# A two-layer encoder trunk: head 0 prepared earlier, modulation blocks moved, the input affine shared by two engines

## The chip, the cores and the metric

The kernel runs on one NeuronCore of one Trainium2 chip. Five engines work from queues of their own: PE (TensorE, matrix products), DVE (VectorE), ACT (ScalarE), POOL (GpSimd) and SP (SyncE, which here only issues DMAs). They meet through semaphores: an instruction waits until a counter has reached a value, and everything behind it in the same queue waits too. The metric is the device time of one execution in microseconds (us); lower is better.

## The reference

Two post-norm layers work on x of 512 tokens by 1024 columns, all in float32. For each layer:

```python
mod = c_act @ w_ada[l] + b_ada[l]                 # 6144 columns
sh_a, sc_a, g_a, sh_m, sc_m, g_m = split(mod, 6)  # 1024 columns each
h = x * (1 + sc_a) + sh_a
proj = h @ w_in[l]                # dilated heads A, low-rank heads B, grouped heads C
y = concat(mixer_A(proj), mixer_B(proj), mixer_C(proj)) @ w_o[l]
x = layer_norm(ALPHA * x + (1 + g_a) * y, ln1_g[l], ln1_b[l])
h = x * (1 + sc_m) + sh_m
y = square(relu(h @ w1[l])) @ w2[l]
x = layer_norm(ALPHA * x + (1 + g_m) * y, ln2_g[l], ln2_b[l])
```

The mixers have 8 heads of kind C (2 key/value heads), 4 of kind A (a band of position biases is added) and 4 of kind B (queries and keys come from compressed vectors cq and ckv through `mla_w_uq` and `mla_w_ukv`, and a part of them is rotated).

## The kernel before, in words

Every product is made exact to about float32 by three products of rounded parts: hi by hi, lo by hi and hi by lo (`three`, L1560 to L1562). So each weight tile (a slab, 128 rows by up to 512 columns) is loaded by SP (L378) into a ring of 8 slots, rounded by ACT into `slab_hi` (`split`, L630), and DVE subtracts to get `slab_lo` (L1014). A slab's slot is loaded again only when PE has used it.

A layer goes through these stages on PE: projections with `w_in` (slabs 0 to 47; the last eight make A's queries and keys, job "aqk"); transposes of C's queries and keys ("tc", L1699, and "tk", L1708) ahead of "aqk", and of ckv ("tkv", L1726) behind it; the up-projections "uq" (B's queries, 36 products), "uk" (B's keys, 12) and "bv" (B's values, 24); the attention; the output projection in two halves ("wo0", slabs 48 to 55, and "wo1", slabs 56 to 63); then the MLP. Slabs 48 to 55 are loaded while "aqk" runs. Orders are written out by hand in each engine's program; what each stage waits for is counted in `evac_act`, `evac_dve` and `bank_ready`.

The attention is a loop of 64 units (16 heads of 4 query tiles) and 8 steps of tail. In a step PE makes the scores of unit s, transposes the probabilities of unit s-3 (L1788) and multiplies those of older units with the values; DVE takes the row maximum (L1212) and the lo part of the transposed probabilities (L1225); ACT takes the exponential (L844); POOL inverts the sum (L558) and scales the probabilities (L559). Ahead of the loop head 0's key and query parts are made: `k_hi` and `q_hi` on ACT (L823, L828), then `k_lo` and the other half of `q_hi` on DVE (L1186, L1193). The buffers of these parts lie over those of cq and ckv, so they can be written only when "uq" is done.

The modulation of layer 0 that is needed later is made in blocks of 512 columns (`ada`, L970): 8 DVE instructions sum the rows of `w_ada`, weighted by c, and a product with ones sums over the partitions. SP loads each block in two halves of 1 MB, between slabs, as `ADA_LOADS` says (block halves by slab). Blocks 0 and 1 are the gate g_a: `gates_job` (L1674) spreads it over the partitions ahead of "tc". Blocks 2 to 5 are sh_m and sc_m: `mods_job` makes them as columns (`mod_cols`, L1523, four products of one column for a block) between "bv" and the first score. A DMA of a later block waits in SP's queue until DVE has used the earlier one.

In layer 1 the gain and shift of the previous layer's norm must still be applied to x. POOL does it in 16 pieces of 512 columns (`affine_part`, L510 and L513), one behind each of the units 8 to 23; for these units DVE inverts the sum (L1219).

## Time and profile before

| what | value |
|---|---|
| median of 3 runs | 1385.57 us (1385.53 to 1386.32) |
| the profiled execution | 1386.18 us, span of its instructions 1384.4 us |
| busy: PE, DVE, ACT, POOL | 95%, 71%, 44%, 24% of the span |
| mean granted TensorE clock | 0.987 of full speed |
| DMA | 164.55 MB, 119 GB/s |

A timeline row gives start, length, engine, line, operation, operands and count; in brackets, how long the engine was idle ahead of it and who released it. The recorded ends of PE's products are modelled and overlap the next start, so its speed is read from start to start. A windows row gives a stretch, its length, each engine's busy time with its instruction count, the granted TensorE clock and the DMA.

### The profile page before, as it was taken

How to read it: one execution, taken by the hardware profiler on the slowest of the kernel's cores; microseconds unless marked ns; L12 is line 12 of the kernel's file. 1: busy time of each engine (PE TensorE's matmuls, PEld its weight loads, DVE VectorE, ACT ScalarE, POOL GpSimd, SP SyncE). 2: the span in 40 equal slices, each digit the busy share in tenths (PEclk: the TensorE clock that was granted, in tenths of full speed). 3: DMA queues.
4: the chain of work that ended last, by engine and by line, in shares of the span. 5: the costliest groups of instructions: out<-in, count | busy, mean ns of one | idle time of the engine just before them, and what ended most of it. 6: DMA issues, size and time to landing. Idle time of an engine off the chain costs nothing.

```text
span 1384.4 us, 19976 instructions
## 1 busy us (share of the span) xinstructions
PE 1317.2 (95%) x6888; PEld 1114.0 (80%) x6888; DVE 982.1 (71%) x1673; ACT 602.7 (44%) x1258; POOL 327.1 (24%) x427
## 2 busy tenths in 40 slices
PE   4899889999999999999999998899999999999995
PEld 2899777788978888888879987678898788888884
DVE  6668889975797778767773747998478565544677
ACT  0447379961631322222236557798163232222321
POOL 0013056641300010001020505966040100001005
PEclk9999999999999999999999998999999999999998
DMA  8863700003356545653324340000236223333332
GB/s 294 297 212 111 236 28 1 28 10 117 116 187 219 189 144 185 220 193 110 99 73 134 104 134 3 1 28 1 91 100 227 92 92 99 99 94 95 98 100 91
DMA packets 88166, 164.55 MB, mean 119 GB/s; under 512 B 8024, under 2 KB 18648, under 8 KB 88080
## 3 DMA queue, kind: packets, MB, share of 16 engines
q1 hardware_dynamic: 87408, 161.08, 35.6%
q10 hardware_dynamic: 672, 2.36, 0.5%
q8 instruction: 50, 0.82, 0.2%
q14 instruction: 36, 0.29, 0.1%
HBM read 159.21 MB, written 4.19 MB: 118 GB/s over the span
## 4 chain that ended last, share of the span: by engine, by line
PE 68%; DVE 15%; POOL 4%; ACT 4%; DMA 4%; issue 3%; SPq 0%; POOLq 0%; ACTq 0%; DVEq 0%
PE bank L1560 21%; PE bank L1562 21%; PE bank L1561 21%; DVE ada_sum L970 3%; PE bank L1788 2%; DVE pt_lo L1225 1%; DVE smax L1212 1%; PE bank L1591 1%; POOL prob L559 1%; DVE h_lo L1335 1%; DVE sqr L1333 1%; DMA ada_w<-in_w_ada 1%; ACT pt_hi L853 1%; DMA slab_raw<-in_w 1%; DVE q_hi L1193 1%
## 5 line engine op out<-in xcount | busy, mean ns | idle before, releaser
L1560 PE MATMUL bank<-hT_hi,slab_hi 128*128 128x512 f32 (+1 forms) x640 | 235.9, 369 | 0.0
L1562 PE MATMUL bank<-hT_hi,slab_lo 128*128 128x512 f32 (+1 forms) x640 | 235.4, 368 | 0.0
L1561 PE MATMUL bank<-hT_lo,slab_hi 128*128 128x512 f32 (+1 forms) x640 | 235.4, 368 | 0.0
L1327 DVE TENSOR_TENSOR slab_lo<-slab_raw,slab_hi 128x512 fp32r<-128x512 f32 x240 | 166.6, 741 | 88.5 <-ACT slab_hi L912 66.1
L1560 PE MATMUL bank<-slab_hi,h_hi 128*128 128x512 f32 x512 | 200.5, 392 | 2.1 <-DVE slab_lo L1327 2.1
L1562 PE MATMUL bank<-slab_hi,h_lo 128*128 128x512 f32 x512 | 199.3, 389 | 0.0
L1561 PE MATMUL bank<-slab_lo,h_hi 128*128 128x512 f32 x512 | 199.3, 389 | 0.0
L1560 PE MATMUL bank<-slab_hi,hT_hi 128*128 128x384 f32 (+3 forms) x448 | 152.9, 341 | 5.0 <-issue 1.8
L1014 DVE TENSOR_TENSOR slab_lo<-slab_raw,slab_hi 128x512 fp32r<-128x512 f32 (+3 forms) x144 | 81.2, 587 | 99.2 <-ACT slab_hi L630 99.0
L1562 PE MATMUL bank<-slab_hi,hT_lo 128*128 128x384 f32 (+3 forms) x448 | 151.2, 337 | 0.0
L1561 PE MATMUL bank<-slab_lo,hT_hi 128*128 128x384 f32 (+3 forms) x448 | 151.2, 337 | 0.0
L1561 PEld LDWEIGHTS bank<-hT_lo,slab_hi 128*128 128x128 f32 x640 | 120.7, 189 | 20.0
L1562 PEld LDWEIGHTS bank<-hT_hi,slab_lo 128*128 128x128 f32 x640 | 120.6, 188 | 20.0
L1560 PEld LDWEIGHTS bank<-hT_hi,slab_hi 128*128 128x128 f32 x640 | 120.6, 189 | 19.8
L970 DVE SCALAR_TENSOR_TENSOR ada_sum<-ada_w,c_col,ada_sum 128x512 f32<-128x512 f32 x168 | 128.0, 762 | 7.7 <-DMA ada_w<-in_w_ada 1.8
L630 ACT ACTIVATE slab_hi<-slab_raw 128x512 fp32r<-128x512 f32 (+3 forms) x144 | 75.0, 548 | 115.7 <-DMA slab_raw<-in_w_o 69.5
L1560 PEld LDWEIGHTS bank<-slab_hi,h_hi 128*128 128x128 f32 x512 | 96.1, 188 | 24.3 <-issue 4.5
L1562 PEld LDWEIGHTS bank<-slab_hi,h_lo 128*128 128x128 f32 x512 | 96.1, 188 | 20.2
L1561 PEld LDWEIGHTS bank<-slab_lo,h_hi 128*128 128x128 f32 x512 | 96.1, 188 | 19.9 <-issue 0.2
L1360 DVE TENSOR_TENSOR acc<-bank,acc 128x512 f32<-128x512 f32 x96 | 59.5, 682 | 63.7 <-PE bank L1562 63.7
L558 POOL TENSOR_TENSOR smax<-smax,mone 128x1 f32<-128x1 f32 x112 | 66.7, 596 | 160.9 <-ACT prob L844 160.7
L1560 PEld LDWEIGHTS bank<-slab_hi,hT_hi 128*128 128x128 f32 x448 | 84.6, 189 | 12.7 <-issue 4.3
(203 smaller groups left out, 2471.4 us busy)
## 6 DMA issues: line engine op xcount, KB each, us to landing
slab_raw<-in_w SPq DMA_DIRECT2D x256, 256.0 KB, 2.8
ada_w<-in_w_ada SPq DMA_DIRECT2D x48, 1024.0 KB, 6.4
slab_raw<-in_w_in SPq DMA_DIRECT2D x48, 192.0 KB, 5.2
slab_raw<-in_w_o SPq DMA_DIRECT2D x32, 256.0 KB, 2.6
slab_raw<-in_w_in SPq DMA_DIRECT2D x16, 256.0 KB, 2.6
band<-bias_rows SPq DMA_DIRECT2D x8, 448.0 KB, 3.4
slab_raw<-in_w_in SPq DMA_DIRECT2D x16, 144.0 KB, 3.5
X<-in_x SPq DMA_DIRECT2D x1, 2048.0 KB, 9.9
```

The source lines that it names most:

```text
L558: after(step(pool.tensor_tensor(smax[:, u % 4, 2:3], smax[:, u % 4, 1:2], mone[:, 0:1], ALU.pow)))
L559: pool.tensor_scalar(p, p, smax[:, u % 4, 2:3], 1.0, ALU.mult, ALU.mult).then_inc(normed, 1)
L630: act.activation(slab_hi[:, slot, 0:width], slab_raw[:, slot, 0:width], ACT.Copy).then_inc(slab_hi_done, 1)
L853: act.activation(pt_hi[:, half % 2, :, (u % 2) * P:(u % 2) * P + P], t_bank(u)[:, :].rearrange("p (k q) -> p k q", k=TT), ACT.Copy).then_i ...
L970: return dve.scalar_tensor_tensor(out=dst, in0=ada_w[:, k // 4, k % 4, :], scalar=c_col[:, 1, k:k + 1], in1=ada_b[:, :] if k == 0 else dst ...
L1014: dve.tensor_tensor(slab_lo[:, slot, 0:width], slab_raw[:, slot, 0:width], f32(slab_hi[:, slot, 0:width]), ALU.subtract).then_inc(slab_lo_ ...
L1327: dve.tensor_tensor(slab_lo[:, slot, :], slab_raw[:, slot, :], f32(slab_hi[:, slot, :]), ALU.subtract).then_inc(slab_lo_done, 1)
L1360: dve.tensor_tensor(dst, set_[t][:, :], dst, ALU.add).then_inc(evac_dve, 1)
L1560: pe.matmul(dst, a_hi, w_hi, start=first, stop=False)
L1561: pe.matmul(dst, a_hi, w_lo, start=False, stop=False)
L1562: return pe.matmul(dst, a_lo, w_hi, start=False, stop=last)
L1788: ins = pe.transpose(t_bank(u)[:, k * P:(k + 1) * P], prob[:, u % 4, k * P:(k + 1) * P], ident[:, :])
```

## The change

Nothing in the arithmetic changes. Seven things move:

- SP's loads of modulation blocks: none stands between slabs 48 and 55 any more; block 3 comes ahead of slab 48, blocks 4 and 5 only after the bands of A's last heads and between the first slabs of "wo1". The blocks change their columns (`ADA_COLS`): first sh_m and sc_m, the gate last.
- DVE sums blocks 2 and 3 ahead of "uq" and blocks 4 and 5 (16 instructions) behind the attention.
- `gates_job` goes from ahead of "tc" into "wo0", behind its seventh slab; `mods_job` goes from ahead of the first score into the four steps behind the last score.
- ACT prepares `k_hi` and `q_hi` of head 0 as soon as "uq" is done, ahead of the evacuations of "uk" and "bv". For that `k_hi`, `k_lo` and `q_lo` change places in memory.
- "bv" writes other banks (6, 7, 4, 5 in place of 0 to 3); its third and fourth tile wait for ACT's evacuation of "uk". The first score no longer waits for the evacuation of "bv"; the first transpose does.
- the four DVE instructions that rotate B's queries (`qB<-tmp`) go into the first four steps of the attention.
- layer 1's affine: POOL does tiles 0 and 1 only, one piece behind every sixth unit from unit 5 to unit 47; DVE does tiles 2 and 3 in "wo0".

On SP in layer 0, from slabs 40 to 47 (`in_w_in`) on; the slabs of `in_w_o` are 48 to 55, and `ada_w` with `ada_b` is a block's half. Before:

```order
L378 DMA slab_raw<-in_w_in 128x512 x8
L378 DMA slab_raw<-in_w_o 128x512 x3
L359 DMA ada_w<-in_w_ada 128x4x512
L361 DMA ada_b<-in_b_ada 1x512
L378 DMA slab_raw<-in_w_o 128x512
L359 DMA ada_w<-in_w_ada 128x4x512
L378 DMA slab_raw<-in_w_o 128x512
L359 DMA ada_w<-in_w_ada 128x4x512
L361 DMA ada_b<-in_b_ada 1x512
L378 DMA slab_raw<-in_w_o 128x512
```

And in the changed kernel:

```order
L383 DMA slab_raw<-in_w_in 128x512 x8
L364 DMA ada_w<-in_w_ada 128x4x512
L366 DMA ada_b<-in_b_ada 1x512
L364 DMA ada_w<-in_w_ada 128x4x512
L383 DMA slab_raw<-in_w_o 128x512 x8
```

Eight slabs now stand together; one block's two halves stand ahead of them.

On ACT, from the evacuation of "uq" (`qB`) to the first exponential of layer 0 (`prob`); `kB` is "uk", `vB` is "bv". Before:

```order
L799 ACTIVATE qB<-bank 64x512
L634 ACTIVATE qB<-bank 64x512
L630 ACTIVATE slab_hi<-slab_raw 128x512 x2
L806 ACTIVATE kB<-bank 64x512
L634 ACTIVATE kB<-bank 64x512
L806 ACTIVATE kB<-bank 64x512
L634 ACTIVATE kB<-bank 64x512
L634 ACTIVATE vB<-bank 128x256 x4
L823 ACTIVATE k_hi<-kC 64x512 x2
L828 ACTIVATE q_hi<-qC 64x512
L634 ACTIVATE mods<-bank 128x8 x2
L844 ACTIVATE prob,smax<-bank,smax 128x512
```

In the changed kernel:

```order
L818 ACTIVATE qB<-bank 64x512
L653 ACTIVATE qB<-bank 64x512
L830 ACTIVATE k_hi<-kC 64x512 x2
L835 ACTIVATE q_hi<-qC 64x512
L844 ACTIVATE kB<-bank 64x512
L653 ACTIVATE kB<-bank 64x512
L844 ACTIVATE kB<-bank 64x512
L653 ACTIVATE kB<-bank 64x512
L653 ACTIVATE vB<-bank 128x256 x4
L859 ACTIVATE prob,smax<-bank,smax 128x512
```

Head 0's three instructions went ahead of eight evacuations, and the two of `mods` left this place.

On DVE, at the same place of layer 0, from the products for the rotation (`tmp`) to the first steps of the attention (`smax`). Before:

```order
L1164 TENSOR_TENSOR tmp<-bank,ropeT 128x512 x2
L1168 TENSOR_TENSOR qB<-tmp 32x512 x4
L1014 TENSOR_TENSOR slab_lo<-slab_raw,slab_hi 128x512
L970 SCALAR_TENSOR_TENSOR ada_sum<-ada_w,c_col,ada_sum 128x512 x3
L1014 TENSOR_TENSOR slab_lo<-slab_raw,slab_hi 128x512
L970 SCALAR_TENSOR_TENSOR ada_sum<-ada_w,c_col,ada_sum 128x512 x3
L1186 TENSOR_TENSOR k_lo<-kC,k_hi 64x512 x2
L1193 TENSOR_TENSOR q_hi<-qC,q_hi 64x512
L1212 TENSOR_REDUCE smax<-bank 128x1 x2
L1193 TENSOR_TENSOR q_hi<-qC,q_hi 64x512
L1212 TENSOR_REDUCE smax<-bank 128x1 x2
```

In the changed kernel:

```order
L1183 TENSOR_TENSOR tmp<-bank,ropeT 128x512 x2
L1206 TENSOR_TENSOR k_lo<-kC,k_hi 64x512 x2
L1213 TENSOR_TENSOR q_hi<-qC,q_hi 64x512
L1232 TENSOR_REDUCE smax<-bank 128x1
L1190 TENSOR_TENSOR qB<-tmp 32x512
L1232 TENSOR_REDUCE smax<-bank 128x1
L1190 TENSOR_TENSOR qB<-tmp 32x512
L1213 TENSOR_TENSOR q_hi<-qC,q_hi 64x512
L1232 TENSOR_REDUCE smax<-bank 128x1
L1190 TENSOR_TENSOR qB<-tmp 32x512
L1232 TENSOR_REDUCE smax<-bank 128x1
L1190 TENSOR_TENSOR qB<-tmp 32x512
```

Between `tmp` and `k_lo` nothing is left; the four rotations stand between the first row maxima.

The diff, cut to its core:

```diff
-ADA_LOADS = {7: [0], 8: [1], 13: [2], 17: [3], 24: [4], 26: [5], 50: [6], 51: [7], 52: [8], 53: [9], 54: [10],
-             55: [11]}
+ADA_LOADS = {7: [0], 8: [1], 13: [2], 17: [3], 24: [4], 26: [5], 47: [6, 7], 55: [8, 9], 56: [10], 57: [11]}
+ADA_COLS = [6, 7, 8, 9, 4, 5]
...
-AFFINE_FROM = 8
+AFFINE_FROM, AFFINE_EACH = 5, 6
...
-    return l > 0 and AFFINE_FROM <= u < AFFINE_FROM + 4 * TT
+    n, off = divmod(u - AFFINE_FROM, AFFINE_EACH)
+    return l > 0 and off == 0 and 0 <= n < 2 * TT
...
+        SETS = {"lnp": LOW, "lnq": LOW, "ad0": bank[:2], "adm": [bank[1]],
+                "bv": [bank[i] for i in (6, 7, 4, 5)], "wo0": ODD, "wo1": EVEN, "lnr": ODD, "lns": ODD, "w1": EVEN}
...
-                        sp.wait_ge(ada_half, 2 * (LAST_AT if l else GATES_AT))
+                        sp.wait_ge(ada_half, 2 * (LAST_AT if l else AHEAD + 4))
...
+                        if l == 0:
+                            sp.wait_ge(maxed, 48)
+                            ada_loads()
+                        if l > 0:
+                            wait_apart(sp, head_ready, l * NH + 13)
+                            for j in range(2):
+                                sp.dma_start(lnxrow[:, j, :], t_in["ln_rows"][l, j:j + 1, :].broadcast_to([P, D])
+                                             ).then_inc(lnx_in, 16)
...
                     if affine_unit(l, u):
-                        n = u - AFFINE_FROM
-                        affine_part(n // 4, n % 4, lnx_g, lnx_b)
+                        n = (u - AFFINE_FROM) // AFFINE_EACH
+                        affine_part(n // 4, n % 4, lnx_g, lnx_b, 2)
...
+                act.wait_ge(bank_ready, l * B_LAYER + ready_before("uq") + 4)
+                act.wait_ge(evac_act, a_at(l, "uk"))
+                prepare_k(0)
+                prepare_q(0)
...
                 act.wait_ge(evac_act, a_at(l, "adm"))
-                prepare_k(0)
-                prepare_q(0)
-                if l == 0:
-                    mods_evac()
-                act.wait_ge(evac_act, a_at(l, "wo0"))
...
+                    if l == 0 and s == UNITS + 5:
+                        mods_evac()
...
                 for i in range(56, 64):
                     split(i, 512)
+                    if l == 0 and i == 60:
+                        gates_evac()
...
+                def rope_of_q(h):
+                    if h == 0:
+                        dve.wait_ge(evac_dve, l * D_LAYER + d_before("uk"))
...
+                    if s < 4:
+                        rope_of_q(s)
...
+                def affine_of_x(t, j):
+                    xs = X[:, t, 512 * j:512 * j + 512]
+                    step(dve.tensor_tensor(xs, xs, lnxrow[:, 0, 512 * j:512 * j + 512], ALU.mult))
+                    settle()
+                    step(dve.tensor_tensor(xs, xs, lnxrow[:, 1, 512 * j:512 * j + 512], ALU.add))
+                if l == 0:
+                    for k in range(8):
+                        ada(4, k)
                 for k in range(8):
+                    if l == 0 and k in (1, 2):
+                        for n in range(4 * k - 4, 4 * k):
+                            ada(5, n)
                     split(56 + k, 512)
+                    if l > 0 and k < 4:
+                        dve.wait_ge(lnx_in, 64)
+                        affine_of_x(2 + k // 2, k % 2)
...
+                def mods_job(b):
+                    pe.wait_ge(exped, UNITS - 2)
+                    pe.wait_ge(ada_half, 2 * (AHEAD + b) + 2)
+                    mod_cols(banks(JOB["adm"])[0], ada_sum[:, b, :], 4 * b)
...
+                pe.wait_ge(evac_act, a_at(l, "uq"))
                 for t in range(TT):
-                    bank_free("bv", t)
+                    if t >= 2:
+                        pe.wait_ge(evac_act, a_at(l, "uk") + t - 1)
...
-                if l == 0:
-                    mods_job()
-                pe.wait_ge(evac_act, a_at(l, "wo0"))
+                pe.wait_ge(evac_act, a_at(l, "uk"))
                 pe.wait_ge(evac_dve, l * D_LAYER + d_before("wo0"))
...
+                    elif l == 0 and s < UNITS + 4:
+                        mods_job(s - UNITS)
+                    if s == T_LAG:
+                        pe.wait_ge(evac_act, a_at(l, "adm"))
...
+                        if l == 0 and k == 6:
+                            pe.wait_ge(evac_act, a_at(l, "ad0"))
+                            gates_job()
```

## Rows read from the trace of the kernel before

**Rows 1.** PE's waits: line waited for, us in total, times, longest
```profile
PE bank L1560 <- ACT qkA L634: 4.5, 1, 4.5
PE bank L1775 <- DVE q_hi L1193: 3.9, 1, 3.9
```

**Rows 2.** Windows of both layers
```profile
126.95:128.67 1.72, 1.72 (x7) 0.71 (x6) 0.00 (x0) 1.52 (x5) 0.00 (x0) 1.00 0.63 180
153.95:164.80 10.85, 6.34 (x25) 5.04 (x24) 8.81 (x14) 6.08 (x12) 0.00 (x0) 0.69 0.88 288
182.20:187.46 5.26, 4.06 (x13) 2.54 (x13) 3.11 (x5) 2.59 (x6) 2.23 (x3) 0.73 0.28 110
297.38:304.48 7.10, 7.04 (x59) 6.51 (x58) 5.51 (x9) 4.67 (x10) 2.45 (x4) 1.00 0.01 2
304.48:326.20 21.72, 21.72 (x98) 17.99 (x97) 5.21 (x10) 4.38 (x7) 0.00 (x0) 1.00 0.27 85
797.10:837.40 40.30, 40.30 (x213) 34.41 (x210) 20.77 (x32) 23.51 (x45) 0.00 (x0) 1.00 0.36 113
841.42:850.40 8.98, 8.26 (x24) 5.87 (x25) 5.45 (x9) 5.87 (x15) 5.68 (x9) 0.50 0.00 0
```

**Rows 3.** SP's timeline in layer 0, at slab 53
```profile
156.83 0.51 SPq L378 DMA_DIRECT2D slab_raw<-in_w_o  x1
```

**Rows 4.** ACT's timeline in layer 0, the same slab
```profile
158.67 0.63 ACT L630 ACTIVATE slab_hi<-slab_raw 128x512 fp32r<-128x512 f32 x1 [4.90 <-DMA slab_raw<-in_w_o]
```

**Rows 5.** PE's timeline in both layers, and in layer 0's MLP (499.94)
```profile
182.20 0.80 PE L1775 MATMUL bank<-k_hi,q_hi 128*128 128x512 f32 x1 [0.33 <-ACT mods L634]
...
304.48 0.40 PE L1560 MATMUL bank<-slab_hi,hT_hi 128*128 128x512 f32 x1
...
499.94 1.84 PE L1523 MATMUL bank<-ones,ada_sum 128*128 128x1 f32 x16
501.64 0.49 PE L1560 MATMUL bank<-slab_hi,h_hi 128*128 128x512 f32 x1
...
841.42 0.77 PE L1775 MATMUL bank<-k_hi,q_hi 128*128 128x512 f32 x1 [3.90 <-DVE q_hi L1193]
...
968.56 0.40 PE L1560 MATMUL bank<-slab_hi,hT_hi 128*128 128x512 f32 x1
```

**Rows 6.** ACT's timeline in layer 1, ahead of the attention
```profile
835.29 0.60 ACT L634 ACTIVATE kB<-bank 64x512 f32<-64x512 f32 x1
...
837.97 1.27 ACT L823 ACTIVATE k_hi<-kC 64x512 fp32r<-64x512 f32 x2
839.26 0.63 ACT L828 ACTIVATE q_hi<-qC 64x512 fp32r<-64x512 f32 x1
```

**Rows 7.** DVE's timeline in layer 1, the same stretch
```profile
831.97 0.69 DVE L1164 TENSOR_TENSOR tmp<-bank,ropeT 128x512 f32<-128x512 f32 x1 [1.35 <-PE bank L1562]
832.69 2.78 DVE L1168 TENSOR_TENSOR qB<-tmp 32x512 f32<-32x512 f32 x4
...
840.60 0.68 DVE L1193 TENSOR_TENSOR q_hi<-qC,q_hi 64x512 fp32r<-64x512 f32 x1
```

**Rows 8.** POOL's timeline in layer 1's attention
```profile
844.96 1.22 POOL L559 TENSOR_SCALAR prob<-prob,smax 128x512 f32<-128x512 f32 x1
...
846.78 0.70 POOL L559 TENSOR_SCALAR prob<-prob,smax 128x512 f32<-128x512 f32 x1
...
857.86 1.73 POOL L510 TENSOR_TENSOR X<-X,lnx_g 128x512 f32<-128x512 f32 x1
```

**Rows 9.** ACT's timeline: the exponential of unit 30 in each layer
```profile
235.61 0.69 ACT L844 ACTIVATE prob<-bank,smax 128x512 f32<-128x512 f32 x1 [0.56 <-DVE smax L1212]
...
899.69 0.69 ACT L844 ACTIVATE prob<-bank,smax 128x512 f32<-128x512 f32 x1 [0.69 <-DVE smax L1212]
```

**Rows 10.** The page: DVE's sums of modulation blocks, and their DMAs
```profile
L970 DVE SCALAR_TENSOR_TENSOR ada_sum<-ada_w,c_col,ada_sum 128x512 f32<-128x512 f32 x168 | 128.0, 762 | 7.7 <-DMA ada_w<-in_w_ada 1.8
...
ada_w<-in_w_ada SPq DMA_DIRECT2D x48, 1024.0 KB, 6.4
```

More of the change, by code:

```diff
@@ L244, in trunk @@
         ODD = [bank[i] for i in (2, 3, 6, 7)]
-        SETS = {"lnp": LOW, "lnq": LOW, "ad0": LOW, "adm": [bank[7]], "wo0": ODD, "wo1": EVEN, "lnr": ODD, "lns": ODD, "w1": EVEN}
+        SETS = {"lnp": LOW, "lnq": LOW, "ad0": bank[:2], "adm": [bank[1]],
+                "bv": [bank[i] for i in (6, 7, 4, 5)], "wo0": ODD, "wo1": EVEN, "lnr": ODD, "lns": ODD, "w1": EVEN}
         def banks(job):
@@ L396, in _, with ada_loads @@
                                      ).then_inc(up_in, 16)
-                    for n in ADA_LOADS.get(i, ()) if l == 0 else ():
-                        sp.wait_ge(ada_half, 2 * AHEAD + n - 1)
-                        ada_load(l, slice(512 * (AHEAD + n // 2), 512 * (AHEAD + n // 2) + 512), n % 2)
+                    def ada_loads(i=i):
+                        for n in ADA_LOADS.get(i, ()):
+                            sp.wait_ge(ada_half, 2 * AHEAD + n - 1)
+                            col = 512 * ADA_COLS[n // 2]
+                            ada_load(0, slice(col, col + 512), n % 2)
+                    if l == 0 and i != 55:
+                        ada_loads()
                     if i == 55:
@@ L503, in _, with affine_part @@
             for l in range(DEPTH):
-                def affine_part(t, part, gain, shift):
+                def affine_part(t, part, gain, shift, ready=1):
                     j = part % 2
@@ L516, in affine_part @@
                     else:
-                        ins.then_inc(x_ready, 1)
+                        ins.then_inc(x_ready, ready)
                 def inv_sqrt(dst, src, n, out_sem):
@@ L795, in _ @@
                 ins.then_inc(evac_act, 1)
+                for k in range(6, 8):
+                    split(48 + k, 512)
                 for b in range(2):
@@ L800, in _ @@
                     evac(qB[0:64, 2 * b + 1, :], src[64:128, :], scale=SC_B)
-                for k in range(6, 8):
-                    split(48 + k, 512)
-                for b in range(2):
-                    act.wait_ge(bank_ready, l * B_LAYER + ready_before("uk") + b + 1)
-                    src = banks(JOB["uk"])[b]
-                    act.activation(kB[0:64, 2 * b, :], src[0:64, :], ACT.Copy)
-                    evac(kB[0:64, 2 * b + 1, :], src[64:128, :])
-                for t in range(TT):
-                    act.wait_ge(bank_ready, l * B_LAYER + ready_before("bv") + t + 1)
-                    evac(vB[:, t, :], banks(JOB["bv"])[t][:, 0:256])
                 def v_src(i):
@@ L828, in prepare_q @@
                     act.activation(q_hi[at, s, :], qs[at, :], ACT.Copy).then_inc(head_hi, 1)
-                act.wait_ge(evac_act, a_at(l, "adm"))
+                act.wait_ge(bank_ready, l * B_LAYER + ready_before("uq") + 4)
+                act.wait_ge(evac_act, a_at(l, "uk"))
                 prepare_k(0)
                 prepare_q(0)
-                if l == 0:
-                    mods_evac()
-                act.wait_ge(evac_act, a_at(l, "wo0"))
+                for b in range(2):
+                    act.wait_ge(bank_ready, l * B_LAYER + ready_before("uk") + b + 1)
+                    src = banks(JOB["uk"])[b]
+                    act.activation(kB[0:64, 2 * b, :], src[0:64, :], ACT.Copy)
+                    evac(kB[0:64, 2 * b + 1, :], src[64:128, :])
+                for t in range(TT):
+                    act.wait_ge(bank_ready, l * B_LAYER + ready_before("bv") + t + 1)
+                    evac(vB[:, t, :], banks(JOB["bv"])[t][:, 0:256])
+                act.wait_ge(evac_act, a_at(l, "adm"))
                 act.wait_ge(evac_dve, l * D_LAYER + d_before("wo0"))
@@ L1126, in _ @@
                     split(40 + k, 512)
+                if l == 0:
+                    for k in range(4):
+                        ada(2, k)
                 for b in range(2, 4):
@@ L1138, in _ @@
                     split(40 + k, 512)
+                if l == 0:
+                    for k in range(4, 8):
+                        ada(2, k)
                 dve.wait_ge(up_hi_done, l * 5 + 5)
@@ L1142, in _ @@
                                       ).then_inc(up_lo_done, 1)
-                def split_and_ada(k):
-                    split(48 + k, 512)
-                    if l == 0:
-                        for n in range(3 * k, 3 * k + 3):
-                            ada(3 + n // 8, n % 8)
                 if l == 0:
                     for k in range(8):
-                        ada(2, k)
+                        ada(3, k)
                 for k in range(4):
-                    split_and_ada(k)
+                    split(48 + k, 512)
                 for b in range(2):
@@ L1159, in _ @@
                                              op0=ALU.mult, op1=ALU.subtract).then_inc(evac_dve, 1)
-                for k in range(4, 6):
-                    split_and_ada(k)
+                for k in range(4, 8):
+                    split(48 + k, 512)
                 for b in range(2):
@@ L1298, in norm_exit @@
                         ht_low(job, k, l_next)
-                dve.wait_ge(evac_act, a_at(l, "wo0"))
+                dve.wait_ge(evac_act, a_at(l, "ad0"))
                 step(dve.tensor_tensor(aff[:, 1, 1, :], colpack[:, 8:16], mods[:, 24:32], ALU.mult))
```

33 lines of the change are left out of this document (12 added, 21 removed), and 4 rows, old and new, of the table JOBS.

## The prediction

> **What bounds the kernel now.** PE is busy for 95% of the span, so I read first what it waits for, then the stretches around these waits, and then the two layers side by side, since they run the same stages and only layer 0 carries the modulation blocks. Of PE's waits two lie where the change works: 4.5 us for `qkA` in layer 0 and 3.9 us for `q_hi` in layer 1 [rows 1]. They cost more than their length, because the clock falls with them: the granted clock is 0.69 around the first, 0.73 when layer 0's attention starts and 0.50 when layer 1's starts, where 1.00 is 2.4 GHz and 0.50 is 1.2 GHz; away from such waits it is 1.00 [rows 2]. The first wait comes from SP's queue: a slab of `w_o` is issued at 156.83, just behind a modulation load, ACT waits 4.90 us for it [rows 3, 4], and the evacuation of `qkA` stands behind it in ACT's queue. The second is a chain: ACT starts `k_hi` only at 837.97, behind its evacuations, and DVE ends `q_hi` at 841.28 [rows 6, 7]. Everything later hangs on PE, so I count PE's time from mark to mark.
>
> **Layer 0 up to the first score.** The gate's products leave PE at 126.95, so "tc" can start there. From "tc" to the end of "bv" layer 1 takes 40.30 us, all of it busy at clock 1.00 [rows 2]; the work is the same in both layers. So layer 0's "bv" should end at 126.95 + 40.30 = 167.25, if nothing in it waits. Three things could. SP: block 3's second half is issued when DVE has summed the rest of block 2, near 139; the slabs behind it land with it, near 146. "aqk" starts near 130 and uses a slab in some 2.7 us, as "wo0" does (21.72 for eight [rows 2]); so slab 53 can be issued when PE has used slab 45, near 147, and lands by 150; ACT needs it by 152.4, when "aqk" ends. DVE: it has 16 of the sums (0.79 apart, busy 0.762 [rows 10]) in this stretch in place of 32, ends them near 149, and `ckvT_lo` is due near 155. The chain of head 0: in layer 1's times "uq" is done at 831.97 [rows 7]; `k_hi` and `q_hi` then take 1.27 + 0.63 from there, and DVE's last half starts 1.34 us behind the start of ACT's `q_hi` and takes 0.68, as it does now (839.26, 840.60) [rows 6, 7]. That makes the head ready at 831.97 + 1.27 + 1.34 + 0.68 = 835.26, 2 us before "bv" ends at 837.40. "uk" is evacuated 1.9 us later than now; two of its evacuations of 0.60 [rows 6] free the bank for "bv"'s third tile near 835.1, 0.8 us ahead of PE, and the fourth near 836.3, 0.35 ahead. So the first score is due at 167.25 in place of 182.20 [rows 5]: -14.95 us. In this sum are the 4.5 us wait, its clock, the gate's 1.72 and the whole stretch of one-column products.
>
> **What layer 0 pays back later.** The gate's products cost their 1.72 us [rows 2] inside "wo0", where PE does not wait today: +1.72. The four one-column blocks cost 1.70 for two (499.94 to 501.64), so 3.4 for four [rows 5]; the tail of the attention has no room for them, since PE is busy for 7.04 of its 7.10 us [rows 2]: +3.4. DVE's 16 sums behind the attention take 16 x 0.79 = 12.6 us in a "wo0" of 21.72 us [rows 2] in which it otherwise subtracts eight slabs. I follow them from the start W of "wo0": block 4 from W+1.9 to W+8.2; its first half releases SP's next load at W+5.1, landed at W+11.5 with the page's 6.4 us [rows 10]; the other load at W+8.2, landed at W+14.6; between them DVE sums the first half (W+11.5 to W+14.7) and subtracts a slab, so block 5 ends near W+18.4. PE wants it behind the seventh slab, at 7/8 of 21.72, W+19.0. Cost nothing, with a margin of 0.6 us; the cover is "wo0" itself.
>
> **The start of the attention.** The scores now start at full clock, which saves some 0.6 us on the first; against that DVE takes one rotation, 0.70 us (2.78 for four [rows 7]), in each of the first four steps. DVE is busy for only 3.11 of the first 5.26 us [rows 2], so 2.15 us of 2.78 fit in. Bounds: -1.0 (the clock's gain alone) and +2.78 per layer; I take 0 against layer 0's attention of today, because the room in the row is near to what is added.
>
> A rule bears on this. POOL's first scaling of probabilities in layer 1 takes 1.22 us, a later one 0.70 [rows 8], and DVE's next `q_hi`, which reads two SBUF tensors, runs at the same time. The Trainium skill ("SBUF — State Buffer", section "SBUF: two separate sides") says that GpSimd and a VectorE instruction with two SBUF inputs share a port pair that one of them locks for its whole instruction. By it each rotation could hold up a scaling; that is a rival below. The sum here goes by the rows alone.
>
> **Layer 1.** The first score follows "bv" at 837.40 in place of 841.42 [rows 2, 5]: -4.02. Its attention then lasts from 841.42 to 968.56, 127.14 us, and layer 0's from 182.20 to 304.48, 122.28 [rows 5]. The 4.86 us between them are all there at unit 30: its exponential comes 53.41 us after the first score in layer 0 and 58.27 in layer 1 [rows 9]. They lie where the clock is 0.50 and where POOL's affine pieces of up to 1.73 us stand behind 16 units in a row [rows 2, 8]. Both causes go: no idle PE ahead, and eight single pieces with five free units between. 16 pieces in a row cost at most 4.86 / 16 = 0.3 us a unit, in units of 122.28 / 64 = 1.9 us, so POOL lacks little for keeping pace even then, and a single piece can be made good in the five free units behind it. Bounds: -4.86, and half of it if each of the eight remaining pieces still cost what one costs now; I take -4.86. The eight half-rows on DVE in "wo0" (16 instructions of some 0.7 us) lie in the 2 us that it waits between slabs there: nothing.
>
> **The sum.** -14.95 + 1.72 + 3.4 - 4.02 - 4.86 = -18.7 us. Against the profiled execution of 1386.18 us (span 1384.4, 1.8 outside) that is 1367.5; the median shown is 0.6 lower, so 1367 would do as well. Range of this case 1364.5 to 1370.5.
>
> **Rivals.**
> 1. The attention's start becomes bound by DVE: the four rotations cost all their 2.78 in both layers, 5.6 us: 1373.1. For it: once the loop runs, a delay never comes back (the 4.86 at unit 30 are still there at the end). Against: the 2.15 us of room.
> 2. The shared port: if each of the first four scalings takes 1.22 in place of 0.70, both layers lose 4 x 0.52 = 2.1: 4.2 us, 1371.7. For it: the first scaling already does [rows 8]. Against: the transposes lag three units behind, so a scaling has some slack.
> 3. Block 5 is late in "wo0": with loads of 10 us in place of 6.4 it ends at W+22.0 and PE waits 3.0: 1370.5. For it: 0.6 us of margin. Against: the other traffic there is slabs alone.
> 4. The `qkA` wait stays, because slab 53 is late behind block 3's load: 4.5 us, and 2.0 for the clock (6.34 us busy in a stretch of 0.69 [rows 2]): 1374.0. Against it the 2.4 us of margin.
> 5. Slower than before: the clock falls in the tail, where one-column products stand between transposes, and stays low through the output projection. 512 columns take 0.43 us at 1.2 GHz and 0.21 at 2.4, so a product loses 0.21; "wo0" and "wo1" have 192, so 41 us: 1408. It decides from 18.7 / 0.21 = 89 such products on. For it: the clock was low behind such products at 182.20 [rows 2]. Against: behind the two blocks in the MLP it was not [rows 5], and each low stretch I see ends within 9 us.
> 6. The waits move and nothing is won: another producer holds the first score where it is, 1386. Nothing in layer 1's 40.30 us without a wait speaks for it.
>
> **How the numbers follow.** The forecast 0.62; rival 1 0.10, rival 2 0.06, rival 3 0.08, rival 4 0.05, rival 5 0.03, rival 6 0.02, and 0.04 that more is won (the tail hides its products or both starts gain a microsecond: 1363). A change of 0.2%, 2.8 us, is about what a measurement of this kernel can tell from none. Faster by more: all but rivals 5 and 6, 0.95; within 0.2%: 0.02; slower: 0.03. The range takes in the forecast, the gain down to 1363 and rivals 1 to 4 up to 1374; what is left out is under 0.1.
>
> **What would show it.** Right: first score of layer 0 near 167 and no PE wait for `qkA`; first score of layer 1 straight behind "bv" at clock 1.00; both attentions equally long but for layer 0's 3.4; "wo0" of layer 0 1.7 us longer without a wait in it. Wrong: a PE wait for `ada_sum` in "wo0" (rival 3), first transposes later than 4.8 us after the first score (1 and 2), a granted clock under 1.00 in "wo0" (5), or an attention of layer 1 still 2 us longer than layer 0's (the affine).

## The result, and the profile after

The changed kernel takes 1375.11 us (median of 4 runs, 1374.85 to 1377.69) against 1385.55 for the kernel before on the same chip; the ratio is 0.993, with a 95% interval of 0.9918 to 0.9943. Run again later on another occasion it took 1374.86 against 1386.86, ratio 0.9914 (0.9901 to 0.9928). So it is faster by 0.7 to 0.9%; the forecast had 1.35%, 1367.5 us, with a range of 1364.5 to 1370.5 beside the sum and a wider one, with the rivals, up to 1374.0. Both end below what was measured.

PE's timeline of the changed kernel, with the rows that answer to [rows 5], some of the start of layer 0's attention (168.85 to 180.06), and the first transpose of X behind layer 0's output projection (338.68):

```profile
168.85 0.40 PE L1809 MATMUL bank<-k_hi,q_hi 128*128 128x512 f32 x1
...
171.16 0.50 PE L1809 MATMUL bank<-k_hi,q_hi 128*128 128x512 f32 x1 [0.76 <-ACT prob L859]
...
173.06 0.63 PE L1826 MATMUL bank<-ident,prob 128*128 128x128 f32 x4 [1.17 <-POOL prob L578]
...
178.73 0.63 PE L1826 MATMUL bank<-ident,prob 128*128 128x128 f32 x4 [0.38 <-DVE pt_lo L1247]
180.06 0.33 PE L1599 MATMUL bank<-pt_hi,v_hi 128*64 128x256 f32 x1 [0.70 <-DVE pt_lo L1247]
...
296.08 0.40 PE L1599 MATMUL bank<-slab_hi,hT_hi 128*128 128x512 f32 x1
...
338.68 0.27 PE L1630 MATMUL bank<-ident,X 128*128 128x128 f32 x1
...
831.32 0.40 PE L1809 MATMUL bank<-k_hi,q_hi 128*128 128x512 f32 x1
...
957.73 0.40 PE L1599 MATMUL bank<-slab_hi,hT_hi 128*128 128x512 f32 x1
```

Neither first score has a wait ahead of it any more, and there is none for `qkA`. From these rows and those of before, span against span (1384.4 to 1373.3 us):

| stretch of PE | before, us | after, us | difference | forecast |
|---|---|---|---|---|
| start to layer 0's first score | 182.20 | 168.85 | -13.35 | -14.95 |
| first score to unit 63's exponential | 116.50 | 118.58 | +2.08 | 0 |
| from there to "wo0" | 5.78 | 8.65 | +2.87 | +3.4 |
| "wo0" and "wo1" | 40.83 | 42.60 | +1.77 | +1.72 |
| to layer 1's first score | 496.11 | 492.64 | -3.47 | -4.02 |
| layer 1's attention | 127.14 | 126.41 | -0.73 | -4.86 |
| the rest | 415.84 | 415.57 | -0.27 | 0 |
| sum | | | -11.10 | -18.71 |

Unit 63's exponential of layer 0 on ACT, in the kernel before and in the changed one:

```profile
298.70 0.68 ACT L844 ACTIVATE prob<-bank,smax 128x512 f32<-128x512 f32 x1
```

```profile
287.43 0.67 ACT L859 ACTIVATE prob<-bank,smax 128x512 f32<-128x512 f32 x1
```

Three rows carry the miss of 7.6 us: the way to the first score (1.6), and the two attentions (2.1 and 4.1). DVE's timeline at the start of layer 0's attention, from its last work on head 0:

```profile
166.09 0.68 DVE L1213 TENSOR_TENSOR q_hi<-qC,q_hi 64x512 fp32r<-64x512 f32 x1
169.52 0.69 DVE L1232 TENSOR_REDUCE smax<-bank 128x1 f32<-128x512 f32 x1 [2.75 <-PE bank L1810]
170.24 0.68 DVE L1190 TENSOR_TENSOR qB<-tmp 32x512 f32<-32x512 f32 x1
170.94 0.69 DVE L1232 TENSOR_REDUCE smax<-bank 128x1 f32<-128x512 f32 x1
171.66 0.68 DVE L1190 TENSOR_TENSOR qB<-tmp 32x512 f32<-32x512 f32 x1
172.36 1.09 DVE L1213 TENSOR_TENSOR q_hi<-qC,q_hi 64x512 fp32r<-64x512 f32 x1
173.37 0.68 DVE L1232 TENSOR_REDUCE smax<-bank 128x1 f32<-128x512 f32 x1
174.08 1.11 DVE L1190 TENSOR_TENSOR qB<-tmp 32x512 f32<-32x512 f32 x1
175.20 0.69 DVE L1232 TENSOR_REDUCE smax<-bank 128x1 f32<-128x512 f32 x1
175.92 1.01 DVE L1190 TENSOR_TENSOR qB<-tmp 32x512 f32<-32x512 f32 x1
```

From the first maximum on DVE shows no wait up to 184; ahead of it stood 2.75 us of idle time, as long as the four rotations. Two of the rotations and a `q_hi` take 1.01 to 1.11 us in place of 0.68. They meet the scalings on POOL, of which the first is long as well:

```profile
171.82 1.09 POOL L578 TENSOR_SCALAR prob<-prob,smax 128x512 f32<-128x512 f32 x1
...
173.96 0.69 POOL L578 TENSOR_SCALAR prob<-prob,smax 128x512 f32<-128x512 f32 x1
...
175.69 0.69 POOL L578 TENSOR_SCALAR prob<-prob,smax 128x512 f32<-128x512 f32 x1
```

In each of these meetings the instruction that started second ends 0.54 to 0.57 us behind the other.

DVE's full queue is not new. Windows of the same stretch behind the first score, units 14 to 21, of the kernel before and then of the changed one at 196, with two more of the changed kernel, from the first score to unit 10 and "wo0" with "wo1" (stretch, length, busy time of PE, PEld, DVE, ACT and POOL, clock, DMA):

```profile
209.35:223.35 14.00, 13.70 (x97) 11.68 (x98) 13.47 (x22) 12.52 (x30) 10.15 (x17) 1.00 0.00 0
```

```profile
168.85:187.62 18.77, 15.19 (x87) 11.55 (x86) 17.23 (x26) 13.48 (x33) 12.67 (x20) 0.91 0.00 1
196.00:210.00 14.00, 13.76 (x99) 11.75 (x98) 13.47 (x23) 12.49 (x30) 10.16 (x17) 1.00 0.01 2
296.08:338.68 42.60, 42.60 (x187) 34.50 (x185) 30.87 (x49) 7.96 (x13) 3.79 (x8) 1.00 0.45 148
```

DVE was busy for 13.47 of 14.00 us in the kernel before too. That row could have been read before the forecast; it read the first 5.26 us alone [rows 2].

In layer 1 the affine loses time at two places, one of which is this, on POOL, DVE and PE (units 35 and 36):

```profile
900.35 1.29 POOL L529 TENSOR_TENSOR X<-X,lnx_g 128x512 f32<-128x512 f32 x1
```

```profile
900.43 1.76 DVE L1206 TENSOR_TENSOR k_lo<-qkA,k_hi 64x512 fp32r<-64x512 f32 x1 [0.25 <-ACT k_hi L830]
...
909.76 0.69 DVE L1206 TENSOR_TENSOR k_lo<-qkA,k_hi 64x512 fp32r<-64x512 f32 x1 [0.46 <-ACT k_hi L830]
```

```profile
858.10 0.33 PE L1599 MATMUL bank<-pt_hi,v_hi 128*64 128x256 f32 x1 [2.04 <-DVE pt_lo L1247]
...
903.46 0.33 PE L1599 MATMUL bank<-pt_hi,v_hi 128*64 128x256 f32 x1 [0.93 <-DVE pt_lo L1247]
```

`k_lo` beside a piece of the affine takes 1.76 us, one head later without it 0.69. It ends at 902.19, 0.55 behind the piece (901.64). The wait at 858.10 is the other place: piece at 854.17, `k_lo` at 854.30.

### The profile page after: what moved, and what is told of

It is laid out like the page before. It is cut to its first block, busy times and chain, and to the rows that moved or that the text cites. A ratio compares the mean times of both kernels' runs of the same rounds, so it can differ in the third digit from the quotient of the medians.

```text
span 1373.3 us, 19982 instructions
## 1 busy us (share of the span) xinstructions
PE 1308.6 (95%) x6888; PEld 1108.5 (81%) x6888; DVE 987.8 (72%) x1673; ACT 603.0 (44%) x1258; POOL 321.6 (23%) x427
## 4 chain that ended last, share of the span: by engine, by line
PE 67%; DVE 15%; DMA 6%; ACT 4%; issue 4%; POOL 2%; SPq 1%; POOLq 0%; DVEq 0%; ACTq 0%
PE bank L1599 21%; PE bank L1600 20%; PE bank L1601 20%; DVE ada_sum L989 3%; DMA ada_b<-in_b_ada 2%; DVE smax L1232 2%; DMA slab_raw<-in_w_in 2%; PE bank L1826 2%; DVE pt_lo L1247 2%; DMA slab_raw<-in_w 1%; ACT pt_hi L870 1%; PE bank L1630 1%; DVE q_hi L1213 1%; ACT k_hi L830 1%; DVE stats L1287 1%
## 5 line engine op out<-in xcount | busy, mean ns | idle before, releaser
L577 POOL TENSOR_TENSOR smax<-smax,mone 128x1 f32<-128x1 f32 x120 | 72.3, 602 | 137.8 <-ACT prob L859 137.6
L931 ACT ACTIVATE slab_hi<-slab_raw 128x512 fp32r<-128x512 f32 x56 | 35.3, 633 | 140.4 <-DMA slab_raw<-in_w 140.2
```

Source lines behind the costliest of these rows:

```text
L577: after(step(pool.tensor_tensor(smax[:, u % 4, 2:3], smax[:, u % 4, 1:2], mone[:, 0:1], ALU.pow)))
L931: act.activation(slab_hi[:, k, :], slab_raw[:, k, :], ACT.Copy).then_inc(slab_hi_done, 1)
```

## The experiments

Each kernel ran five rounds beside the kernel before; the times compare best as ratios to it. Theory A: the rotations fill DVE at the start, and cost 2.05 us in each layer. Theory B: a piece of the affine and DVE's `k_lo` exclude each other. The rivals stand in the expectations. The start of unit 10's and of unit 63's exponential behind the layer's first score (ACT's timeline) shows where an attention loses time. The rows are in the order of the sections below.

A profile is of one execution, and in some of them the granted clock fell to about 0.50 for a few us at a place where it stayed at 1.00 in others. So it did behind the first score of layer 0 in the rows "rotations at 8 to 24", "clashing beat" and "affine shared", behind that of layer 1 in "rotations in B", "rotations ahead" and "affine in A", and later in layer 1 in "clashing beat" and "changed, again". Set against those others, the marks there come 0.3 to 1.3 us late.

| kernel | median us | ratio to before | layer 0: unit 10, 63 | layer 1: unit 10, 63 |
|---|---|---|---|---|
| before | 1386.67 to 1387.08 | 1 | 16.72, 116.50 | 17.65, 121.37 |
| rotations at 8 to 24 | 1375.57 | 0.9923 (0.9910 to 0.9937) | 17.62, 119.78 | 16.54, 120.92 |
| affine, clear beat | 1373.17 | 0.9901 (0.9885 to 0.9916) | 18.77, 118.58 | 18.77, 120.13 |
| affine, clashing beat | 1377.80 | 0.9931 (0.9917 to 0.9944) | 20.04, 119.87 | 19.54, 123.56 |
| first two together | 1374.65 | 0.9912 (0.9898 to 0.9925) | 16.82, 118.92 | 16.53, 120.43 |
| changed, again | 1374.86 | 0.9914 (0.9901 to 0.9928) | 18.75, 118.53 | 18.75, 121.13 |
| rotations in B, clear beat | 1373.16 | 0.9902 (0.9887 to 0.9917) | 16.11, 117.99 | 16.54, 119.95 |
| the same, affine off POOL | 1374.50 | 0.9906 (0.9890 to 0.9921) | 16.12, 118.00 | 16.13, 118.01 |
| rotations ahead, clear beat | 1370.34 | 0.9882 (0.9867 to 0.9898) | 16.19, 115.98 | 16.50, 117.81 |
| the same, affine in A | 1368.65 | 0.9875 (0.9860 to 0.9890) | 16.17, 115.94 | 16.58, 116.88 |
| the same, affine shared | 1369.98 | 0.9876 (0.9861 to 0.9891) | 17.08, 116.85 | 16.16, 116.09 |
| changed, head 0 late | 1383.35 | 0.9981 (0.9972 to 0.9990) | 19.32, 119.15 | 19.34, 121.22 |

**The rotations later.**

```diff
+ROTATE_AT = (8, 16, 20, 24)
...
-                    if s < 4:
-                        rope_of_q(s)
...
+                    if s in ROTATE_AT:                # at the end of the step
+                        rope_of_q(ROTATE_AT.index(s))
```

> The changed kernel with one edit: DVE's four one-row-block rotations leave steps 0 to 3 of the attention and stand at steps 8, 16, 20 and 24, where DVE prepares no half of K. In the changed kernel unit 10's exponential starts 18.77 us behind the first score of layer 0 (168.85 to 187.62), in the kernel before 16.72 (182.20 to 198.92), and DVE has no gap from 169.52 to 182. Theory A, DVE's queue binds the start and the rotations are what fills it: the 2.05 us come back in each layer, and unit 10 is again at 16.7 or less behind the first score; 2 x 2.05 = 4.1, so 1375.1 - 4.1 = 1371.0 us, and up to 0.6 less in each layer since the clock is now full at the first scores (1369.8). Rival, POOL's scaling of the probabilities paces the start (PE waits 1.17 and 0.47 us for it there): then only the time by which the rotations stretch POOL's first scaling goes (1.09 against 0.69 us), 0.4 in each layer: 1374.3 us, and unit 10 stays near 18.4.

1375.57 us: neither. Unit 10 came at 16.54 in layer 1 as theory A says, but unit 63 at 120.92, where the changed kernel has 120.63: the 2.2 us were given back. In layer 0, with the clock at 0.66 from 171 to 176, unit 10 came at 17.62. Behind the rotations of steps 16, 20 and 24 PE now waits, in layer 0 for 0.90, 0.87 and 0.92 us. DVE's and PE's timelines around the one of step 16:

```profile
197.16 0.69 DVE L1246 TENSOR_TENSOR pt_lo<-bank,pt_hi 128x512 fp32r<-128x512 f32 x1
197.88 0.68 DVE L1191 TENSOR_TENSOR qB<-tmp 32x512 f32<-32x512 f32 x1
198.58 0.69 DVE L1233 TENSOR_REDUCE smax<-bank 128x1 f32<-128x512 f32 x1
199.30 0.69 DVE L1246 TENSOR_TENSOR pt_lo<-bank,pt_hi 128x512 fp32r<-128x512 f32 x1
```

```profile
200.05 0.33 PE L1600 MATMUL bank<-pt_hi,v_hi 128*64 128x256 f32 x1 [0.90 <-DVE pt_lo L1246]
```

The product waits for the `pt_lo` that the rotation and a maximum stood ahead of. DVE is full in the loop as well, not at its start alone.

**The affine's beat.**

```diff
-AFFINE_FROM, AFFINE_EACH = 5, 6
+AFFINE_FROM, AFFINE_EACH = 5, 4      # the clear beat; 7, 4 in the clashing one
```

> The changed kernel with one number edited: POOL's eight pieces of the affine in layer 1's attention follow units 5, 9, 13, ..., 33 (every fourth) in place of 5, 11, 17, ..., 47 (every sixth). In the changed kernel layer 1's attention loses 1.04 us against layer 0's at unit 13 and 1.04 more at unit 38. There a piece of 1.29 us on POOL lies beside DVE's low half of K, which reads two SBUF tensors and then takes 1.76 us in place of some 0.7. Theory B, the two engines exclude each other at SBUF and the beat of six brings two pieces upon a preparation of K: at every fourth unit behind step 2 of a head no piece meets one, both losses go, 1375.1 - 2.1 = 1373.0 us, and layer 1's exponentials stand as far behind the first score as layer 0's at every unit. Rival, POOL has too little room for a piece: with three free units between pieces in place of five it falls behind more, up to 0.3 us for each of eight pieces as the 16 pieces in a row did before: 1375.1 + 2.4 = 1377.5 us at most, and no gain.

> The changed kernel with one number edited: the eight pieces follow units 7, 11, 15, ..., 35, the same beat of four as in the run beside it, but a piece now always starts when DVE stands at the first step of a head, where it prepares the low half of a new K in four of the eight cases (steps 12, 28, 32 and 36). Theory B (shared SBUF access): four losses of 1.04 us in place of two, 1375.1 + 2.1 = 1377.2 us, and 4.2 us above the run with the clear beat; the four K preparations take 1.3 to 2.4 us beside the piece and 0.7 a half elsewhere. Rival (POOL's room): the same time as the run with the clear beat, since the load and the spacing are the same.

The medians are 4.6 us apart (4.2 expected) with the same number and spacing of pieces. DVE's timeline with the clashing beat, the preparations at steps 12, 28, 32, 36 and 40; only the last has no piece beside it:

```profile
855.13 2.34 DVE L1206 TENSOR_TENSOR k_lo<-kC,k_hi 64x512 fp32r<-64x512 f32 x2 [0.38 <-ACT k_hi L830]
885.61 1.77 DVE L1206 TENSOR_TENSOR k_lo<-qkA,k_hi 64x512 fp32r<-64x512 f32 x1 [0.23 <-ACT k_hi L830]
894.55 1.60 DVE L1206 TENSOR_TENSOR k_lo<-qkA,k_hi 64x512 fp32r<-64x512 f32 x1 [0.40 <-ACT k_hi L830]
903.44 1.75 DVE L1206 TENSOR_TENSOR k_lo<-qkA,k_hi 64x512 fp32r<-64x512 f32 x1 [0.25 <-ACT k_hi L830]
912.75 0.69 DVE L1206 TENSOR_TENSOR k_lo<-qkA,k_hi 64x512 fp32r<-64x512 f32 x1 [0.46 <-ACT k_hi L830]
```

Theory B holds for the clash: `k_lo` is long exactly where a piece stands beside it. In the profiles its price is less than the 4.6 us. Layer 1's attention is 3.43 us longer with the clashing beat (123.56 against 120.13), and 0.77 of that is there at unit 10, ahead of the first `k_lo` that meets a piece, where the clock was 0.72 from 840 to 846; some 2.7 us are left for the place. Another 1.29 us of the two profiles lie in layer 0, where both kernels run the same code and the clock differed.

The clear beat came within 0.2 us of its forecast partly by luck. The two steps of about 1 us are gone, but layer 1 still ends 1.55 us behind layer 0 (120.13, 118.58), in steps of 0.3 to 0.5 at the units 13, 18, 26 and 30, where no piece meets a `k_lo`. The attention is 0.50 us shorter than in the changed kernel (1.00 against its second profile), not 2.1. The rival is right in part.

**Both edits.** The rotations at steps 8 to 24 and the clear beat in one kernel.

> The changed kernel with both edits: rotations at steps 8, 16, 20, 24 and the affine pieces behind units 5, 9, ..., 33. By theories A and B together: 1375.1 - 4.1 - 2.1 = 1368.9 us, down to 1367.7 if the full clock at the first scores shows; both layers' attentions then run alike but for the tail of layer 0. By the two rivals: 1374.3 to 1376.7 us.

1374.65 us, in the range of the rivals: moving the rotations into the loop did not help here either. Layer 0, with the clock at full, has unit 10 at 16.82 and unit 63 at 118.92.

**The changed kernel again.**

> The changed kernel as it is, to have it on the same chip and beside the same runs of the kernel before as the three runs with it. Every theory expects what was measured: 0.993 of the time before, and both attentions with unit 10's exponential 18.77 us behind the first score.

As expected; its first score of layer 0 is at 167.63, 1.2 earlier than in the first profile, and its first transposes of x, ahead of anything that changed, are earlier by as much (43.83 against 45.08).

**The rotations in the heads of B.**

```diff
+ROTATE_AT = (42, 46, 50, 54)          # and AFFINE_EACH = 4
```

> The changed kernel with the pieces behind units 5, 9, ..., 33 and the four rotations at the ends of steps 42, 46, 50 and 54, each two steps ahead of the head of B that uses it. Theory A as first put (only the start is full) fell with the rotations at steps 8 to 24: the 2.2 us won at unit 10 were given back by unit 30, 0.8 us for each rotation. Theory C: DVE is full in all heads of C (busy 13.47 of 14.00 us from 196 to 210 of the changed kernel, PE waiting 0.7 to 1.2 us for `pt_lo` wherever DVE has one instruction more), and it has room only in the heads of B, where PE waits for nothing (16.00 of 16.00 us busy from 252 to 284, DVE 15.16 to 15.54). Then 2.05 us come back in each layer and stay: 4.1, and 0.5 for the affine's beat as measured: 4.6 below the changed kernel (1375.1 - 4.6 = 1370.5 us), attention of layer 0 125.2 and of layer 1 123.9 long. Rival, a rotation costs its 0.7 wherever it stands in the attention: 4.1 given back, 1374.6 us.

1373.16 us: theory C fell, and the rival came nearer. At unit 32 layer 0 is 2.65 us ahead of the changed kernel (57.32 against 59.97), at unit 63 only 0.6. With the run that has the rotations ahead of the attention (two sections below) as zero the four rotations cost 117.99 - 115.98 = 2.0 us here, 0.5 each. That DVE had 0.5 to 0.8 us idle in 16 was no room for 0.68 at a given place.

**The affine off POOL.** As that run, with all 16 instructions on DVE in "wo0"; the core of the diff:

```diff
-    return l > 0 and off == 0 and 0 <= n < 2 * TT
+    return False
...
-                    if l > 0 and k < 4:
-                        affine_of_x(2 + k // 2, k % 2)
+                    if l > 0:
+                        affine_of_x(k // 2, k % 2)
```

> As the run with the rotations in the heads of B, and all 16 instructions of the affine of layer 1's X on DVE between the slabs of the first output projection (two instructions behind each of the eight slabs, in place of two behind each of four): POOL has no piece in the attention, DVE no reciprocal for it. Theory B with POOL's own time: what layer 1 still loses against layer 0 with the clear beat (120.13 against 118.58 us at unit 63) goes, 1.5 us more: 1369.0 us, and both layers' exponentials stand alike. Rival: the four slabs that now carry two instructions of 0.7 more each make DVE late in the projection: 4 x 1.4 = 5.6 us at most there, 1376 us.

1374.50 us. Both theories are right, each about its stretch: the attentions are alike (118.00, 118.01), so what layer 1 loses comes from POOL's pieces and their reciprocals; and from "wo0" to the last product it takes 403.45 us in place of 400.62. The first wait in that stretch, for X behind the projection, is 2.15 us, and 1.07 in the run before; behind it the granted clock is 0.61 from 997 to 1001, where it was 1.00 in the run before.

**The rotations ahead of the attention.**

```diff
+                for h in range(4):
+                    rope_of_q(h)
                 prepare_k(0)
                 prepare_q(0)
...
-                    if s < 4:
-                        rope_of_q(s)
```

> The changed kernel with the pieces behind units 5, 9, ..., 33, and the rotations put back where they were before the change, on DVE ahead of head 0's `k_lo`; the rest of the early preparation stays. In the changed kernel DVE is idle for 2.75 us between its last half of `q_hi` (166.09 + 0.68) and the first maximum (169.52), so 2.78 us of rotations delay the first score by 0.7 at most, against 2.05 us won behind it (unit 10 at 16.7 or less): by theory C 1.35 in each layer and 0.5 for the beat, 3.2 below the changed kernel: 1371.9 us. Rival, the early head needs the rotations away: the chain of head 0 is late by all of 2.78 in each layer, 1375.1 + 2 x (2.78 - 2.05) - 0.5 = 1376.1 us.

1370.34 us, better than theory C had it. DVE's timeline in layer 0:

```profile
163.93 2.78 DVE L1190 TENSOR_TENSOR qB<-tmp 32x512 f32<-32x512 f32 x4
166.74 1.40 DVE L1206 TENSOR_TENSOR k_lo<-kC,k_hi 64x512 fp32r<-64x512 f32 x2
168.07 0.68 DVE L1213 TENSOR_TENSOR q_hi<-qC,q_hi 64x512 fp32r<-64x512 f32 x1
169.63 1.29 DVE L1234 TENSOR_REDUCE smax<-bank 128x1 f32<-128x512 f32 x2 [0.88 <-PE bank L1810]
171.90 0.69 DVE L1213 TENSOR_TENSOR q_hi<-qC,q_hi 64x512 fp32r<-64x512 f32 x1 [0.98 <-ACT q_hi L835]
...
174.34 0.42 DVE L1263 TENSOR_TENSOR v_lo<-vC,v_hi 128x256 fp32r<-128x256 f32 x1 [0.56 <-ACT v_hi L889]
```

Windows from the first score, 5.26 us as in [rows 2] and up to unit 10:

```profile
168.89:174.15 5.26, 3.19 (x14) 2.00 (x14) 3.18 (x5) 3.40 (x9) 2.65 (x4) 1.00 0.00 0
168.89:185.08 16.19, 13.44 (x85) 10.59 (x86) 13.21 (x22) 13.21 (x33) 12.39 (x20) 1.00 0.01 2
```

Head 0 is ready at 168.75, and the first score starts at 168.89 with no wait recorded; from the first transposes of x to it this profile takes 123.67 us, the changed kernel 123.77. So in layer 0 the same four instructions cost nothing that shows here, 118.58 - 115.98 = 2.60 us at the attention's start, 118.92 - 115.98 = 2.94 at steps 8 to 24 and 2.0 in the heads of B.

The median falls by less than the attentions do: by 2.83 us from the clear beat to this run, while the two attentions are 2.60 and 2.32 shorter. In these two profiles the first score stands at 166.38 and at 168.89. Of the 2.51 between them 1.46 lie ahead of the first transposes of x; for the other 1.05 no cause is shown.

**Where the affine costs least.** The rotations ahead, and the pieces behind units 25 to 53; then six of the pieces on POOL behind units 33 to 53 and the rest on DVE.

```diff
+AFFINE_FROM, AFFINE_EACH = 25, 4
```

> As the run with the rotations ahead, with one number edited: the eight pieces follow units 25, 29, ..., 53 in place of 5, 9, ..., 33. There layer 1 loses 1.83 us against layer 0 between the units 6 and 30 (0.42 at unit 6, 0.77 at 13, 1.11 at 18, 1.41 at 26, 1.78 at 30) and 0.05 from there to unit 63. Theory D: POOL has no time to spare among the heads of C, where a unit lasts 1.76 us and a piece adds 1.29 to POOL's own 1.30, and some among the heads of A, where a unit lasts 1.95; the six pieces behind unit 32 then cost nothing and the two ahead some 0.35 each: 1.83 - 0.7 = 1.1 us less, 1370.3 - 1.1 = 1369.2 us. Rival, a piece costs 0.2 to 0.3 us wherever it stands: no change, 1370.3.

```diff
+AFFINE_FROM, AFFINE_EACH = 33, 4
+PIECES = [(0, 0), (0, 1), (0, 2), (0, 3), (1, 0), (1, 2)]
-                    if l > 0 and k < 4:
-                        affine_of_x(2 + k // 2, k % 2)
+                    if l > 0 and k < 5:
+                        affine_of_x((3 + k) // 2, (3 + k) % 2)
```

> As the run before this, with six pieces on POOL, behind units 33, 37, ..., 53, and the ten instructions of the other five half-rows on DVE in the first output projection (the run with all 16 there lost 2.8 us between the projection's start and the end, the runs with eight lost nothing). Theory D: layer 1's attention is as long as layer 0's up to unit 63 (115.98), 1.8 below the run with the rotations ahead, and the fifth half-row costs a quarter of 2.8, 0.7: 1369.2 us, as the run beside it. Rival, DVE has no room for even one half-row more: 2.8 lost, 1371.3.

1368.65 us and 1369.98 (1366.95 to 1371.6): theory D's forecast holds, and the times don't tell the two apart. Layer 1's attention loses 0.94 us against layer 0's in the first (1.83 before), and some 0.4 of either is there at unit 6, ahead of any piece, where the clock had fallen. From unit 33 on the pieces of the first cost 0.17. In the second run the attention of layer 1 is 121.86 us long in place of 122.65, and "wo0" to the end 400.22, so the fifth half-row cost nothing. The first is faster than both kernels, than the one before by 1.25% (1.1 to 1.4%).

**Head 0 late.**

```diff
-                prepare_k(0)                  # on ACT, behind "uq"
-                prepare_q(0)
+                prepare_k(0)                  # on ACT, behind "bv"
+                prepare_q(0)
```

> The changed kernel with one part undone: ACT prepares head 0 (`k_hi`, `q_hi`) behind its evacuations of `kB` and `vB`, as before the change, and all else stays. The prediction's step: the early head is worth the whole wait in front of the first score. ACT's last evacuation ends 0.6 us behind the end of `bv` (169.43 against 168.85 in layer 0); then `k_hi` 1.27, DVE's last half 1.34 behind the start of `q_hi` and 0.68 long: the first score 3.9 us later in each layer, and up to 0.6 more where the clock falls: 1374.9 + 7.8 = 1382.7 us, up to 1384. Rival, in layer 0 the gain came from the wait for `qkA` and the modulation loads alone: only layer 1 gets 3.9 longer, 1378.8.

1383.35 us, 8.5 above the changed kernel: the early head is most of what the change gains in the end. PE's timeline, the two first scores:

```profile
170.91 0.77 PE L1807 MATMUL bank<-k_hi,q_hi 128*128 128x512 f32 x1 [3.90 <-DVE q_hi L1211]
...
837.31 0.77 PE L1807 MATMUL bank<-k_hi,q_hi 128*128 128x512 f32 x1 [3.90 <-DVE q_hi L1211]
```

Both layers wait 3.90 us again.

## Why the prediction was wrong

The direction and the terms of the two first scores held; the wider range was missed by 1.1 us. Most of the miss comes from the two attentions.

- **The first scores: held.** Neither has a wait, as forecast, and head 0 late puts back 3.90 us in each layer. Layer 0's row falls short by 1.6 us, and 1.14 of it lies ahead of anything that changed: PE's first transposes of x come at 45.08 in this profile, at 43.94 in that of before, and between 43.5 and 45.2 in the other kernels. From there to the first score the changed kernel takes 123.77 us in place of 138.26, a gain of 14.49 for the 14.95 forecast.
- **The gate in "wo0", and the tail: held.** +1.77 for +1.72. PE is busy for all of the 42.60 us from 296.08 at a clock of 1.00, so rivals 3 and 5 are out, and with no wait for `qkA` rival 4 is too; the tail hides half a microsecond of its 3.4.
- **The start of the attention: the step that failed.** The forecast set 2.15 us of DVE's idle time against 2.78 of rotations and took 0. Both sides of this were off. From the first score to unit 10 DVE is busy for 17.23 of 18.77 us in the changed kernel, and for 13.21 of 16.19 with the rotations ahead: 4.02 us of work more, of which 1.44 found idle time and 2.58 made the attention longer. The work is more than 2.78 because the rotations met POOL's scalings: by their rows they took 3.48, and a `q_hi` 0.40 more than alone. And the idle time was no room. It is still there at full clock without the rotations (busy for 3.18 of 5.26 us, before 3.11), as waits for the first scores, for ACT's `q_hi` and for its `v_hi` (0.88, 0.98 and 0.56). A rotation that stands between two maxima delays the next one: the exponentials of units 2, 3 and 4 come 0.90, 1.75 and 2.66 us later than with the rotations ahead.
- **Why that loss stays.** DVE is full through the heads of C, so what it loses early does not come back: 2.60 us in layer 0, and 2.64 in layer 1 at unit 10 (18.77, against 16.13 in the run with the affine off POOL). That is near the upper bound of 2.78 and near rival 1, which had 0.10 of the chance; that it comes so near is partly luck, since the 2.60 are more work (4.02) less some idle time (1.44), and the 2.78 of rival 1 had the rotations alone and no idle time. The sign set for rivals 1 and 2, first transposes later than 4.8 us after the first score, did not show: they come at 173.06, 4.21 behind it. The other bound shows too: with the rotations ahead, unit 10 comes at 16.19 in place of 16.72, the gain of full clock that was put at some 0.6.
- **Layer 1's affine: mis-sized, and one cause not seen.** It was to cost nothing in eight single pieces. Against layer 0 it still costs 2.05 us (120.63, 118.58), which the forecast had named as a sign of being wrong: 1.02 at unit 13 and 0.92 at the units 37 and 38, where a piece meets `k_lo`, and 0.13 at unit 30. "Can be made good in the five free units behind it" held for the six pieces that meet no `k_lo`; the meeting was left out. With three free units, in the clear beat, pieces among the heads of C do cost 0.3 to 0.5 us each at four units. The run without pieces on POOL shows that this comes from the pieces and their reciprocals on DVE; which of the two, and why at these units, stays open.
- **The rule on the shared port.** It was weighed for POOL's scalings alone, as rival 2; of the first four, one took 1.09 us and three took 0.69. It cost more on DVE's side: rotations that met a scaling took 1.11 and 1.01 in place of 0.68, and `k_lo` beside a piece took 1.60 to 1.77 in place of 0.69. In all six meetings of the two, two here and four in the clashing beat, `k_lo` started 0.06 to 0.23 us behind the piece and ended 0.54 or 0.55 behind its end. The Trainium skill ("SBUF — State Buffer", section "SBUF: two separate sides") says that whichever instruction starts first gets the shared pair for its whole length and that the other is blocked. The traces agree with it: at most 0.15 of the 0.69 us of a `k_lo` ran beside the piece.

With 2.08 and 4.13 for the attentions (in layer 1 the same 2.08 and the affine's 2.05), 1.60 and 0.55 for the ways to the first scores, and -0.53, 0.05 and -0.27 for the rest, 1367.5 becomes 1375.1.

## What to carry to other kernels

Before an instruction is moved into a loop, read the busy share of its engine over the loop, not over the stretch where it is put. With DVE at 13.47 of 14.00 us, or at 15.16 to 15.54 of 16.00, each of these instructions cost 0.5 to 0.7 us wherever it stood in the loop, and nothing that shows in the 2.75 us of idle time just ahead. Idle time between the links of a chain is not room either: ask what the next instruction of that queue waits for, and who waits for it. Where POOL reads SBUF in long instructions and DVE in instructions with two SBUF operands, lay their beats side by side before choosing a spacing; the spacing alone says nothing. And before two profiles are compared mark by mark, compare their granted clock there.
